# The expert stage's down product on split parts, and the shared expert's output kept in DRAM meanwhile

## What was changed

The down weights are split as the gate/up weights are: ScalarE writes both halves' high parts into `dS` (`down_high`), VectorE the low part of half 0 (`down_low`), GpSimd that of half 1 (`low`). The activations are split too (`aS`), the low part by VectorE. TensorE then does 12 fp32r matmuls per block in place of 4 float32 ones, half 0 first. The room for `dS` comes from laying two gate/up buffers over `k.mix`; the shared expert's output that was there goes to DRAM in `route` (8 stores of 512 KB) and comes back behind the residual, in the last round of `experts` (8 loads).

```diff
@@ -109,7 +109,7 @@
         self.ones = keep("ones", [P, P])
         self.eye = keep("eye", [P, P])
         self.mix = keep("mix", [P, KT, T])
-        at_mix = nc.sbuf_base - KT * T * 4
+        self.at_mix = at_mix = nc.sbuf_base - KT * T * 4
         self.hG = nc.alloc_sbuf_tensor_at("gate_h", [P, 2, KT, HALF], F32R, offset=at_xT)
         self.wraw = [nc.alloc_sbuf_tensor_at(f"gate_raw{x}", [P, 2, KT // 2, P], F32, offset=at_mix + at * T * 4) for x, at in enumerate((0, 7))]
         self.wG = [nc.alloc_sbuf_tensor_at(f"gate_w{x}", [P, RING, 2, KT // 2, P], F32R, offset=at_mix + at * T * 4) for x, at in enumerate((1, 4))]
@@ -124,7 +124,8 @@
         self.hT2 = self.keep("hT2", [P, KT, T])
         at_hT2 = self.nc.sbuf_base - KT * T * 4
         self.xS = self.nc.alloc_sbuf_tensor_at("exp_x", [P, 2, 2, KT, P], F32R, offset=at_hT2 + 4 * T * 4)
-        self.gu0 = self.nc.alloc_sbuf_tensor_at("exp_gu0", [P, KT, 2 * DE], F32, offset=self.at_xT)
+        self.gu0 = [self.nc.alloc_sbuf_tensor_at(f"exp_gu{u}", [P, KT, 2 * DE], F32, offset=at)
+                    for u, at in enumerate((self.at_xT, self.at_mix, self.at_mix + 4 * T * 4))]
         self.wd0 = [self.nc.alloc_sbuf_tensor_at(f"exp_wd{u}", [P, 2, D], F32, offset=self.at_xT + (4 + 2 * u) * T * 4) for u in range(2)]
         self.idx = self.keep("idx", [P, P], I32)
         self.widx = self.keep("widx", [P, 2, P], I32)
@@ -2866,7 +2867,10 @@
             sp.dma_start(ebd[:, :], ebi[:]).then_inc(st_eb, 16)
             sp.wait_ge(st_eb, 16)
             sp.dma_start(eball[:], ebd.rearrange("p o -> o p").to_broadcast([P, NBLK])).then_inc(ld_back, 16)
-            sp.wait_ge(st_x, 16 * KT)
+            for i in range(NTT):
+                sp.wait_ge(d_taken, i + 1)
+                sp.dma_start(k.scratch["shared"][i], acc[:, i]).then_inc(st_x, 16)
+            sp.wait_ge(st_x, 16 * (KT + NTT))
 
         @block.scalar
         def _(act):
@@ -3081,19 +3085,20 @@
     nc, I = k.nc, k.I
     PR = KT // 2
     with Stage(k, "exp") as s:
-        gu = [k.gu0] + [s.sb(f"gu{u}", [P, KT, 2 * DE]) for u in range(1, STREAMS)]
+        gu = k.gu0 + [s.sb(f"gu{u}", [P, KT, 2 * DE]) for u in range(3, STREAMS)]
         wd = k.wd0 + [s.sb(f"wd{u}", [P, 2, D]) for u in range(2, STREAMS)]
         wS = s.sb("wS", [P, PR, 2, 2, 2 * DE], F32R)
+        dS = s.sb("dS", [P, 2, 2, D], F32R)
         x, y, xS = k.hT2[:, 0:2], k.hT2[:, 2:4], k.xS
         idx, widx, didx = s.sb("idx", [P, 2], I32), s.sb("widx", [P, STREAMS], I32), s.sb("didx", [P, STREAMS], I32)
         none = s.sb("none", [P, 1], I32)
         sg, a = s.sb("sg", [P, 2, DE]), s.sb("a", [P, 2, DE])
-        aT = s.sb("aT", [P, 2, P])
+        aS = s.sb("aS", [P, 2, 2, P], F32R)
         ld_gu, ld_wd = ([s.sem(f"{n}{u}") for u in range(STREAMS)] for n in ("ld_gu", "ld_wd"))
         ld_x, st_y = ([s.sem(f"{n}{b}") for b in range(2)] for n in ("ld_x", "st_y"))
-        names = "idx_ready xtr_ready xhi_ready xlo_ready hi_ready lo_ready pair_done sg_ready sgg_ready act_ready atr_ready at_taken down_ready y_taken ld_res none_ready"
+        names = "idx_ready xtr_ready xhi_ready xlo_ready hi_ready lo_ready pair_done sg_ready sgg_ready act_ready atr_ready at_taken down_ready y_taken ld_res none_ready dhi_ready dlo_ready dlo_pool alo_ready"
         (idx_ready, xtr_ready, xhi_ready, xlo_ready, hi_ready, lo_ready, pair_done, sg_ready, sgg_ready, act_ready, atr_ready, at_taken,
-         down_ready, y_taken, ld_res, none_ready) = (s.sem(n) for n in names.split())
+         down_ready, y_taken, ld_res, none_ready, dhi_ready, dlo_ready, dlo_pool, alo_ready) = (s.sem(n) for n in names.split())
         block = s.block()
         yrow = k.scratch["yrow"].rearrange("(p b) n -> p b n", p=P)
         hrow = k.scratch["hrow"]
@@ -3114,10 +3119,14 @@
                     sp.dma_start(yrow[:, bass.ds(i + starts[u], 1), :], y[:, u % 2:u % 2 + 1, :]).then_inc(st_y[u % 2], 16)
                     if last and u == 1:
                         wait(sp, lo_ready, i * (STREAMS * PR) + PR)
-                        wait(sp, down_ready, i * STREAMS + 2)
+                        wait(sp, dlo_ready, i * STREAMS + 2)
+                        wait(sp, dlo_pool, i * STREAMS + 2)
                         for t in range(KT):
                             sp.dma_start(k.xT[:, t], k.scratch["x1"][t]).then_inc(ld_res, 16)
-            sp.wait_ge(ld_res, 16 * KT)
+                        wait(sp, lo_ready, i * (STREAMS * PR) + 3 * PR)
+                        for t in range(NTT):
+                            sp.dma_start(k.mix[:, t], k.scratch["shared"][t]).then_inc(ld_res, 16)
+            sp.wait_ge(ld_res, 16 * (KT + NTT))
 
         @block.gpsimd
         def _(pool):
@@ -3150,9 +3159,14 @@
                 settled(pool.tensor_copy(widx[:, u:u + 1], k.widx[:, 0 if isinstance(i, int) and i == 0 else 1, bass.ds(i + starts[u], 1)]))
                 fetch(gu[u][:].rearrange("p k n -> p (k n)"), widx[:, u:u + 1], w_gu, ld_gu[u])
 
+            def low(j, u):
+                wait(pool, dhi_ready, j * 2 + 2)
+                pool.tensor_tensor(dS[:, 1, 1], wd[u][:, 1], dS[:, 1, 0], ALU.subtract).then_inc(dlo_pool, 1)
+
             def down(i, u, starts):
                 wait(pool, ld_wd[u], i * 16, 16)
-                wait(pool, down_ready, i * STREAMS + (u + 1 - STREAMS))
+                wait(pool, dlo_ready, i * STREAMS + (u + 1 - STREAMS))
+                wait(pool, dlo_pool, i * STREAMS + (u + 1 - STREAMS))
                 settled(pool.tensor_tensor(didx[:, u:u + 1], widx[:, u:u + 1], none[:], ALU.add))
                 fetch(wd[u][:].rearrange("p f n -> p (f n)"), didx[:, u:u + 1], w_down, ld_wd[u])
 
@@ -3170,7 +3184,11 @@
                         gate_up(i + 1, u, starts)
                     if not (last and u):
                         rows(*after(i, u, 3), starts)
+                    if not first(i, u):
+                        low(i * STREAMS + (u - 1), (u - 1) % STREAMS)
+                    if not (last and u):
                         down(*after(i, u, 3), starts)
+            low(i * STREAMS + (STREAMS - 1), STREAMS - 1)
             pool.reg_sub(copied, following, 1)
             pool.wait_ge(idx_ready, copied)
             for b in range(2):
@@ -3192,7 +3210,13 @@
             def turned(j):
                 wait(act, atr_ready, j + 1)
                 wait(act, down_ready, j)
-                act.activation(aT[:].rearrange("p f n -> p (f n)"), k.ps[:, 3, 0:DE], ACT.Copy).then_inc(at_taken, 1)
+                act.activation(aS[:, 0].rearrange("p f n -> p (f n)"), k.ps[:, 3, 0:DE], ACT.Copy).then_inc(at_taken, 1)
+
+            def down_high(j, i, u):
+                wait(act, ld_wd[u], i * 16 + 16, 16)
+                wait(act, down_ready, j)
+                for f in range(2):
+                    act.activation(dS[:, f, 0], wd[u][:, f], ACT.Copy).then_inc(dhi_ready, 1)
 
             def output(j, i, u):
                 wait(act, down_ready, j + 1)
@@ -3213,6 +3237,7 @@
                         rows_high(j + 1, *after(i, u, 1))
                     if not first(i, u):
                         turned(j - 1)
+                        down_high(j - 1, *after(i - 1, u, STREAMS - 1))
                     for pr in range(PR):
                         if pr == PR - 1:
                             wait(act, pair_done, j * PR + PR)
@@ -3222,6 +3247,7 @@
                             high(j + 1, *after(i, u, 1), pr)
             output(j - 1, i, STREAMS - 2)
             turned(j)
+            down_high(j, i, STREAMS - 1)
             output(j, i, STREAMS - 1)
 
         @block.vector
@@ -3234,6 +3260,15 @@
             def low(j, u, pr):
                 wait(dve, hi_ready, j * PR + (pr + 1))
                 dve.tensor_tensor(wS[:, pr, 1], gu[u][:, 2 * pr:2 * pr + 2], wS[:, pr, 0], ALU.subtract).then_inc(lo_ready, 1)
+
+            def turned(j):
+                wait(dve, at_taken, j + 1)
+                dve.tensor_tensor(aS[:, 1].rearrange("p f n -> p (f n)"), k.ps[:, 3, 0:DE], aS[:, 0].rearrange("p f n -> p (f n)"),
+                                  ALU.subtract).then_inc(alo_ready, 1)
+
+            def down_low(j, u):
+                wait(dve, dhi_ready, j * 2 + 1)
+                dve.tensor_tensor(dS[:, 0, 1], wd[u][:, 0], dS[:, 0, 0], ALU.subtract).then_inc(dlo_ready, 1)
 
             low(0, 0, 0)
             rows_low(0, 0)
@@ -3245,6 +3280,9 @@
                     more = not (last and u == STREAMS - 1)
                     if more:
                         rows_low(j + 1, (u + 1) % STREAMS)
+                    if not first(i, u):
+                        turned(j - 1)
+                        down_low(j - 1, (u - 1) % STREAMS)
                     for pr in range(PR):
                         if pr == PR - 1:
                             g = k.ps[:, 2 if u % 2 == 0 else 6, :]
@@ -3255,6 +3293,8 @@
                             dve.tensor_tensor(a[:, u % 2], sg[:, u % 2], g[:, DE:2 * DE], ALU.mult).then_inc(act_ready, 1)
```

(26 more changed lines are left out.)

## What the kernel has to compute

```python
def expert_block(args):                       # 128 rows of one expert
    tok_b, w_b, e = args
    xb = h[tok_b]
    y = (jax.nn.silu(xb @ w_gate[e]) * (xb @ w_up[e])) @ w_down[e]
    return y.astype(F32) * w_b[:, None]
...
shared = (jax.nn.silu(h @ ws_gate) * (h @ ws_up)) @ ws_down
return (routed + shared.astype(F32)).astype(h.dtype)
```

## Baseline

| | |
|---|---|
| median of 3 runs | 4452.14 us (4447.35 to 4452.6) |
| profiled execution, its own time | 4450.87 us |
| span of its trace | 4449.1 us |
| PE busy, DVE, ACT, POOL, over the span | 87%, 50%, 38%, 25% |
| first and last down product (its first matmul) | 3374.6 us, 4290.8 us |
| first down to the last, share of the span | 21% |

### Profiler output for the unedited kernel

One profiled execution on the slowest core, in us unless ns is written; L12 is line 12 of the kernel. 1 busy time (PEld: TensorE's weight loads), 2 busy tenths in 40 slices (PEclk: granted clock), 3 DMA queues, 4 the chain that ended last, 5 costly groups with the idle time before them and its releaser, 6 DMA issues. The chain is left out here.

```text
span 4449.1 us, 76920 instructions
## 1 busy us (share of the span) xinstructions
PE 3879.1 (87%) x30452; PEld 2829.1 (64%) x30452; DVE 2246.4 (50%) x2751; ACT 1691.0 (38%) x2147; POOL 1113.7 (25%) x955
## 2 busy tenths in 40 slices
PE   6999888888896998978997979888788999999963
PEld 3888666666675887766675745543445666666643
DVE  3366554553663001745554652741355666666647
ACT  1111244442332111444443440620205666666634
POOL 2222113111332221222221310000004444444434
PEclk8999899888898999989988989999798999999985
DMA  6765324112423432342113314411208878798857
GB/s 221 226 223 190 127 98 142 63 43 83 133 95 114 138 122 92 116 136 78 65 43 135 122 52 170 163 41 38 108 20 346 309 295 311 298 382 339 309 191 258
DMA packets 282899, 715.71 MB, mean 161 GB/s; under 512 B 35856, under 2 KB 127632, under 8 KB 265744
## 3 DMA queue, kind: packets, MB, share of 16 engines
q1 hardware_dynamic: 221296, 383.68, 25.2%
q0 software_dynamic: 48960, 283.17, 16.9%
q10 hardware_dynamic: 12384, 45.09, 2.6%
HBM read 626.90 MB, written 164.63 MB: 178 GB/s over the span
## 5 line engine op out<-in xcount | busy, mean ns | idle before, releaser
L467 PE MATMUL ps<-s_proj_hS,s_proj_wS 128*128 128x512 f32 x3216 | 765.8, 400 | 63.0 <-POOL s_proj_wS L357 63.0
L467 PEld LDWEIGHTS ps<-s_proj_hS,s_proj_wS 128*128 128x128 f32 x3216 | 613.1, 191 | 211.7 <-ACT s_proj_wS L417 63.8
L3284 PE MATMUL ps<-s_exp_wS,exp_x 128*128 128x512 f32 x2208 | 538.6, 399 | 0.0
L3284 PEld LDWEIGHTS ps<-s_exp_wS,exp_x 128*128 128x128 f32 x2208 | 408.9, 189 | 92.1
L522 PE MATMUL ps<-gate_h,gate_w 128*128 128x512 f32 x1536 | 414.9, 422 | 37.4 <-PEq L150 19.3
L509 POOL TENSOR_TENSOR gate_w<-gate_raw,gate_w 128x512 fp32r<-128x512 f32 x128 | 187.4, 1466 | 819.7 <-ACT gate_w L503 819.0
L522 PEld LDWEIGHTS ps<-gate_h,gate_w 128*128 128x128 f32 x1536 | 293.8, 196 | 141.0 <-issue 52.4
L3236 DVE TENSOR_TENSOR s_exp_wS<-s_exp_gu,s_exp_wS 128x1024 fp32r<-128x1024 f32 x276 | 337.8, 1224 | 46.2 <-ACT s_exp_wS L3190 43.2
L385 DVE COPY s_proj_o<-ps 128x512 f32<-128x512 f32 x66 | 45.6, 690 | 561.7 <-PE ps L467 561.7
L3190 ACT ACTIVATE s_exp_wS<-s_exp_gu 128x1024 fp32r<-128x1024 f32 x276 | 292.0, 1058 | 61.7 <-PE ps L3284 56.1
L357 POOL TENSOR_TENSOR s_proj_wS<-s_proj_w,s_proj_wS 128x1024 fp32r<-128x1024 f32 x67 | 169.6, 2533 | 567.3 <-ACT s_proj_wS L417 567.3
(11 more groups left out here) (471 smaller groups left out, 6613.4 us busy)
## 6 DMA issues: line engine op xcount, KB each, us to landing
yrow<-keep_hT SPq DMA_DIRECT2D x92, 512.0 KB
keep_mix<-in_w_ada_dram SPq DMA_DIRECT2D x80, 512.0 KB, 7.1
s_proj_w<-in_w_in_dram SPq DMA_DIRECT2D x66, 512.0 KB
proj<-s_proj_o ACTq DMA_DIRECT2D x66, 512.0 KB
gate_raw<-in_w_in_dram SPq DMA_DIRECT2D x128, 256.0 KB, 3.2
yrow<-keep_xT SPq DMA_DIRECT2D x4, 8192.0 KB, 49.1
s_rw_edge<-proj SPq DMA_DIRECT2D x34, 512.0 KB, 3.8
s_mix_sg<-gates SPq DMA_DIRECT2D x32, 512.0 KB
```

The source lines that it names most:

```text
L467: mm = pe.matmul(k.ps[:, 6 + half if last else 2 * b + half, :], wS[:, b, x, t, :], hS[:, y, t, half * HALF:(half + 1) * HALF], start=(t = ...
L3284: mm = pe.matmul(k.ps[:, 2 if u % 2 == 0 else 6, :], xS[:, u % 2, h, 2 * pr + t, :], wS[:, pr, w, t, :], start=(pr == 0 and t == 0 and h + ...
```

## On the chip

Run time went up by 3.6%.

| | before | changed |
|---|---|---|
| median | 4451.9 us (4447.35 to 4452.6, 4 runs) | 4610.49 us (4603.57 to 4616.71, 4 runs) |
| ratio | | 1.036, 95% interval 1.0342 to 1.0378 |
| span of the profiled execution | 4449.1 us | 4612.7 us |

What follows compares the result with a forecast made beforehand. TensorE bounds the expert stage before; changed, GpSimd paces blocks at 9.7 us, 0.41 us less over some 89 spacings, 36 us gained. Less 11.5 us outside the loop, about 25 us gained: 4427 us, between 4402 and 4458.

Steps and rivals of the forecast that it cites:

- the sum for GpSimd: Expert stage, per block: 6.9 us own work with issue gaps plus a 2.53 us subtraction makes 9.5 us, 9.7 with added waits.
- the way to slower: Expert stage: GpSimd's subtraction beside VectorE's takes 3.1 us, GpSimd paces blocks at 10.2 us, kernel about 4472 us; slower: 0.16.
- the forecast of 9.7: Expert stage: blocks 9.7 us apart, paced by GpSimd, 0.41 us less over some 89 spacings, 36 us gained.
- TensorE's own need: Expert stage: twelve matmuls of 2.83 us replace the 3.43 us down product, so TensorE alone needs 9.5 us a block.
- ScalarE's two more copies: Expert stage: two copies of about 1.06 us each take ScalarE from 6.7 to 8.8 us a block.
- Keeping the shared output in DRAM: Outside the loop: last store adds about 3 us at the start, the reload 7 us at the end.
- The prediction's 11 us for 4 MB: Last round's reload behind the residual: 4 MB takes some 11 us at dense-stretch rates, 7 us of it on the end.

## Review

### Why the prediction was wrong

It forecast 4427 us, 25 us faster than before; 4610 us was measured, 158 us slower.

**The cause.** GpSimd's subtraction and VectorE's subtractions, each with two operands in SBUF, exclude each other. GpSimd's work per block took 11.6 us with no wait for another engine in three blocks of four (in the fourth, of some 12.6 us, it waited 2.4 us for VectorE), TensorE needed about 9.5, so TensorE waited for GpSimd's low part of the down weights: 101 us in 1000 us, and another 31 us for VectorE, which came late to its part of the activations. Blocks came every 11.76 us where they came every 10.11 us. With that one subtraction moved from GpSimd to VectorE, and all the rest of the change in place, the kernel took 4424.8 us beside 4450.7 us before (ratio 0.9936, interval 0.9915 to 0.9958). With the subtraction left on GpSimd and VectorE's gate/up subtractions cut to 8 columns it took 4429.3 us, and with GpSimd filling with zeros in place of subtracting 4491.8 us. 152 of the 163.6 us between the two profiled spans arise between the expert stage's first instruction on GpSimd and its last output copy.

**The step that failed** is the sum for GpSimd: 6.9 us for its own work plus 2.53 us for a subtraction as measured in another stage, so 9.5 us, 9.7 with waits. It treated GpSimd's instructions as if they kept their lengths beside a VectorE with more work. The subtraction did keep its length, 2.46 us. The small instructions did not. Mean lengths in the loop, in ns:

| GpSimd instruction | before | changed | changed, VectorE's large subtractions cut to 8 columns | changed, filling in place of subtracting |
|---|---|---|---|---|
| subtraction, or the two fills | none | 2468 | 2733 | 2319 |
| offset of the down gather, 1 column | 184 | 937 | 189 | 195 |
| issue of the down gather | 1012 | 1764 | 1007 | 1652 |
| copy of the row index, 1 column | 720 | 492 | 197 | 199 |
| issue of the row gather | 1431 | 1615 | 987 | 1524 |

The last four come to 3.35 us before, 4.81 us in the changed kernel and 2.38 us with VectorE's subtractions cut down: 2.4 us of an 11.6 us block is GpSimd standing behind VectorE. The sum closes with them: 6.9 us before, 2.5 for the subtraction, 1.5 more for these four, 0.2 idle behind the subtraction and on average 0.6 of waiting for VectorE to free a gate/up buffer make 11.7 us, beside the 11.76 measured. The sign was there to be read in the trace of the kernel before. The copy of the row index (L3139) had a mean of 715 ns, and the copy of the weight index (L3150), the same operation of one column, 199 ns. In a block looked at, the first ran from 3807.17 for 0.68 us beside a VectorE subtraction with both operands in SBUF, which ended at 3807.80; the second from 3805.17 for 0.19 us beside one (from 3805.08, 1.22 us) that has one operand in PSUM. The sum even carried the 1 us a block that this cost already, as if it were work.

**The other half of it** was not in the prediction at all: GpSimd stops VectorE too. VectorE's subtractions on the gate/up weights went from a mean of 1.22 us to 1.76 us, although they do the same, because one in four of them took up to 3.98 us; a row of three took 5.66 us. Where GpSimd only filled, the three took 3.50 us and the one-column offset 0.19 us, though the issue of the down gather still took 1.65. Where VectorE's were cut to 8 columns, one in four of them took ten times as long as the rest: 1.86 us in the block looked at, to the end of GpSimd's subtraction.

This is what the Trainium skill states in "SBUF — State Buffer", section "Who interferes with whom": a VectorE instruction with two SBUF inputs contends with a GpSimd instruction that reads SBUF, and not with one that only writes. The traces agree on both halves: 5.66 us for VectorE's three beside GpSimd's subtraction, 3.50 us beside its fills. The page also tells, in "Summary: rules for kernel authors", that the one that comes second is blocked until the first has finished; here VectorE's row ended 1.08 us after GpSimd's subtraction did, about one subtraction of 1.22 us, which fits. Which of the two is second cannot always be read from the recorded starts: in one block VectorE's was recorded at 3770.62 and GpSimd's at 3770.75, and it was VectorE's that took 3.57 us.

**What was named as the way to slower** was near and still missed: it had GpSimd pace the blocks at 10.2 us, by a subtraction stretched to 3.1 us, and 4472 us. The engine was the right one, but what stretched was not the subtraction, and GpSimd's 11.6 us a block lie 1.9 us over the forecast of 9.7, not 0.5.

**What held.** TensorE's own need: forecast 9.5 us a block, and with VectorE's subtractions cut down blocks came every 9.54 us with TensorE busy for 797.6 of 800 us. With both low parts on VectorE they came every 9.77 us over 850 us and every 9.67 us inside a round. The forecast of 9.7 was GpSimd's pace, and GpSimd did not set the pace there, so that these two agree is in part luck. ScalarE's two more copies did not pace anything, even with VectorE busy 188 of 200 us. Keeping the shared output in DRAM, by itself, cost 9.9 us (ratio 1.0024, interval 1.0015 to 1.0034); the prediction had 10 for it, 3 at the start, where 2.76 was read, and 7 at the end, where 7.5 was read. (The prediction's 11 us for 4 MB goes with 379 GB/s, the rate early in the stage, from 3360 to 3380; at the 315 GB/s of the loop it would be 13.3.) The total forecast of 4427 us lies close to the 4424.8 us of the variant without GpSimd's subtraction, but that is the time of another kernel.

**What stays open.** With GpSimd filling, blocks still came every 10.45 us, so how the 1.65 us that a block of the changed kernel is longer than before would divide between GpSimd's waits and VectorE's was not separated further. GpSimd's subtraction took 2.47 us beside VectorE's full work and 2.73 us beside the reduced one; the traces don't tell why. TensorE's granted clock fell as well: it was 0.96 over 1000 us of the changed kernel's loop and 1.00 before, and after a wait of 4.04 us for GpSimd it was 0.60 from 3773.00 to 3777.30, partly at its lower level of 1.2 GHz, where six matmuls took 2.36 us beside 1.64 elsewhere; what part of the loss that is was not separated. Three of the variants (the unused subtraction added on GpSimd, the fills, VectorE's work cut down) have one run each; they differ from the kernel that each is held against by 41, 119 and 181 us, and the widest spread among the repeated runs of one variant was 21 us. The profiled runs also reach the expert stage at times that differ by 26 us, which the total times carry. The lengths of the stage itself, from its first GpSimd instruction to its last output copy, leave every reading as it is:

| kernel | expert stage, us |
|---|---|
| before | 968.4 |
| changed | 1120.4 |
| before, with the shared output kept in DRAM | 967.8 |
| the same, with an unused subtraction on GpSimd | 1022.6 |
| changed, both low parts of the down weights on VectorE | 936.4 |
| changed, VectorE's large subtractions cut to 8 columns | 922.1 |
| changed, GpSimd filling in place of subtracting | 1010.4 |

### What to carry to other kernels

Before giving work to GpSimd beside VectorE, ask whether VectorE's instructions have two SBUF operands and GpSimd's read SBUF. If so their times add up, and a busy share of 25 or 45% on GpSimd is no room. Look for a tiny GpSimd instruction that takes several times what its twin takes: it shows how long the engine already stands, and here that grew with a subtraction added to either engine (from 3.35 us a block in four small instructions to 4.81 us with it on GpSimd, to 3.60 with it on VectorE). An engine that issues the gathers is a poor home for a helper's work, as its queue carries the whole pipeline; here the subtraction cost 1.22 us on the VectorE that seemed fuller, and well over 2.5 us on the GpSimd that seemed free.

### What was not expected of the hardware

The issue of an indirect gather on GpSimd is slowed by VectorE's subtractions as well, from 1.01 us to a mean of 1.76 us and to 2.00 us in single cases, although VectorE touches none of its data. It takes its indices from SBUF; that this reading is what waits is inferred, and was not tried by itself. GpSimd's fills of 1536 and 1024 float32 columns took 1.38 and 0.94 us, less than half of the time of a subtraction per column, and were never seen to stop for VectorE.
